# One-core forward pass: row shapes of expert weights, column form of the modulation, and how expert results are stored and summed

**Profiler page.** How to read it: one execution, slowest core, us unless ns; L and a number is a source line. 1 busy time by engine, 2 the same in 40 slices (tenths; PEclk the granted TensorE clock), 3 DMA queues, 4 the chain that set the end, 5 groups by cost and what they waited for, 6 DMA issues and landing times.

```text
span 2201.4 us, 26408 instructions
## 1 busy us (share of the span) xinstructions
PE 2034.7 (92%) x9748; PEld 1688.6 (77%) x9748; DVE 1554.5 (71%) x1719; ACT 1308.7 (59%) x1390; POOL 111.8 (5%) x101
## 2 busy tenths in 40 slices
PE   6998797799999989999999999999999999999687
PEld 4787686678887878787888878787877877787576
DVE  5644673555457678888988888888889854664565
ACT  5444267443444467777777777777776755444243
POOL 0000210000000031000000000000007001000000
PEclk9999899899999999999999999999999999999698
DMA  9753542445555159999999999999999957154100
GB/s 354 237 179 106 172 157 75 153 159 187 192 171 191 59 215 394 360 391 356 381 369 369 387 364 376 371 383 355 379 369 378 353 172 229 51 165 136 39 1 29
DMA packets 236505, 537.23 MB, mean 244 GB/s; under 512 B 12453, under 2 KB 23697, under 8 KB 236305
## 3 DMA queue, kind: packets, MB, share of 16 engines
q1 hardware_dynamic: 225536, 515.80, 65.4%
q10 hardware_dynamic: 9072, 14.14, 1.8%
q0 software_dynamic: 1824, 6.31, 0.8%
HBM read 523.10 MB, written 13.12 MB: 244 GB/s over the span
## 4 chain that ended last, share of the span: by engine, by line
PE 80%; DVE 9%; ACT 6%; issue 4%; DMA 2%; ACTq 0%; DVEq 0%; SPq 0%; POOLq 0%; POOL 0%
PE bank L394 23%; PE bank L396 23%; PE bank L395 23%; DVE WL L944 3%; PE bank L508 2%; ACT WH L940 2%; PE bank L520 1%; PE bank L300 1%; DMA ring<-in_w_ada 1%; PE bank L2291 1%; PE bank L534 1%; PE bank L532 1%; PE bank L530 1%; PE bank L361 1%; ACT XTH L1104 1%
## 5 line engine op out<-in xcount | busy, mean ns | idle before, releaser
L944 DVE TENSOR_TENSOR WL<-ring,WH 128x2048 fp32r<-128x2048 f32 (+1 forms) x487 | 1116.1, 2303 | 367.3 <-ACT WH L940 364.5
L940 ACT ACTIVATE WH<-ring 128x2048 fp32r<-128x2048 f32 (+1 forms) x487 | 928.1, 1910 | 429.0 <-PE bank L396 403.6
L394 PE MATMUL bank<-WH,XTH 128*128 128x512 f32 (+2 forms) x1936 | 761.5, 393 | 30.9 <-DVE XTL L321 7.9
L396 PE MATMUL bank<-WH,XTL 128*128 128x512 f32 (+2 forms) x1936 | 751.0, 388 | 0.0
L395 PE MATMUL bank<-WL,XTH 128*128 128x512 f32 (+2 forms) x1936 | 750.9, 388 | 0.0
L394 PEld LDWEIGHTS bank<-WH,XTH 128*128 128x128 f32 x1936 | 370.8, 192 | 111.7 <-issue 19.2
L396 PEld LDWEIGHTS bank<-WH,XTL 128*128 128x128 f32 x1936 | 369.8, 191 | 74.6
L395 PEld LDWEIGHTS bank<-WL,XTH 128*128 128x128 f32 x1936 | 370.9, 192 | 70.3
L394 PE MATMUL bank<-WH,HTH 128*128 128x512 f32 x588 | 234.3, 398 | 28.2 <-DVE WL L944 19.2
L396 PE MATMUL bank<-WH,HTL 128*128 128x512 f32 x588 | 230.8, 393 | 0.0
L395 PE MATMUL bank<-WL,HTH 128*128 128x512 f32 x588 | 230.7, 392 | 0.0
(11 more groups left out here) (392 smaller groups left out, 1473.5 us busy)
## 6 DMA issues: line engine op xcount, KB each, us to landing
ring<-in_od_we_gate SPq DMA_DIRECT2D x112, 1024.0 KB, 7.0
ring<-in_od_we_up SPq DMA_DIRECT2D x112, 1024.0 KB, 7.3
ring<-in_od_we_down SPq DMA_DIRECT2D x112, 1024.0 KB, 6.9
ring<-in_w_in SPq DMA_DIRECT2D x20, 1024.0 KB, 5.1
ring<-in_fox_w_in SPq DMA_DIRECT2D x16, 1024.0 KB, 5.3
ring<-in_nsa_w_in SPq DMA_DIRECT2D x14, 1024.0 KB, 5.0
ring<-in_w_ada SPq DMA_DIRECT2D x12, 1024.0 KB, 14.1
ring<-in_ev_w_in SPq DMA_DIRECT2D x12, 1024.0 KB, 5.3
```

What stands on the lines that cost most here:

```text
L394: nc.tensor.matmul(out, x[0], wt[0][:, k, :], start=start, stop=False, skip_group_check=check)
L396: return nc.tensor.matmul(out, x[1], wt[0][:, k, :], start=False, stop=stop, skip_group_check=check)
L940: nc.scalar.activation(wh, slot_ap(n, nk, width), ACT.Copy).then_inc(hi_made, 1)
L944: nc.vector.tensor_tensor(wl, slot_ap(n, nk, width), wh.bitcast(F32), ALU.subtract).then_inc(lo_made, 1)
```

**Timings so far.**

- median of three runs: 2201.31 us (2200.31 to 2206.27)
- profiled execution: own time / span: 2203.12 us / 2201.4 us
- granted TensorE clock, mean: 0.964
- busy: TensorE, VectorE, ScalarE, GpSimd: 2034.7, 1554.5, 1308.7, 111.8 us
- chain that ended last, by engine: PE 80%, DVE 9%, ACT 6%, issue 4%, DMA 2%
- DMA, whole span: 537.23 MB, mean 244 GB/s

**Reference program.**

```python
# first block: modulation, then projections, pool and attention branches
mod = c @ w_ada[l] + b_ada[l]                      # (1, 3072), w_ada is 1024 x 3072
shift, scl, gate = jnp.split(mod, 3, axis=-1)
h = rms_norm(x, g_norm[l]) * (1.0 + scl[:, None, :]) + shift[:, None, :]
proj = h @ w_in[l]
...
x = x + gate[:, None, :] * (merged @ w_out[l])
...
# second block, odd layer: 8 experts, 2 per token, 1024 -> 3584 -> 1024
logits = (t @ w_router).astype(F32)
top_val, top_idx = lax.top_k(logits, TOP_K)
gates = jax.nn.softmax(top_val, axis=-1)
combine = jnp.einsum('tk,tke->te', gates, jax.nn.one_hot(top_idx, N_EXPERTS, dtype=F32))
y = jnp.zeros_like(t)
for e in range(N_EXPERTS):
    y = y + combine[:, e:e + 1].astype(t.dtype) * swiglu(t, we_gate[e], we_up[e], we_down[e])
```

**Patch.**

1. Modulation. `c` is held as two columns (high and low part), w_ada comes in rows of 1024 columns, and each product needs two matmuls. The two partial rows are copied out and turned into columns by products with ones, where bias and norm gain are columns too. X is normalised and transposed before the modulation is known; scale and shift are applied to the transposed operand. The gate's third of w_ada moves behind w_in in the stream, and its products stand between two transpose stages after the attention.
2. Experts. Gate and up weights come in rows of 1024 columns for pairs of hidden slices (the seventh slice stays single, 512 columns); the order of silu, multiply, transposes and down products follows the pairs.
3. Results. A tile's result is multiplied by its gates as it leaves PSUM, and the gathering transfers add rows straight to X; GpSimd computes nothing there. The combining matrix becomes 0 or 1.

```diff
-        c_ada = [cols(w["w_ada"], 512 * i, 512) for i in ada_order]
-
+        def ada_chunks(i):
+            return [(chunk(kcols(w["w_ada"], D * i, D, a, 2), 2, D), a, 2) for a in range(0, KD, 2)]
+
+        c_scale, c_shift = ada_chunks(1), ada_chunks(0)
         in1_order = [1024, 1536, 2048, 0, 512, 2560, 3072, 3584, 4096, 4608]
         c_in1 = [cols(w["w_in"], c, 512) for c in in1_order]
+        c_gate1 = ada_chunks(2)
         c_pup, c_aup = rows_of(w["w_pool_up"], 0, 4), rows_of(w["w_attn_up"], 0, 4)
...
+        pairs_ = [(f, min(f + 2, CF)) for f in range(0, CF, 2)]
+        LAST = len(pairs_) - 1
+
+        def pieces(j):
+            return 2 * (pairs_[j][1] - pairs_[j][0])
+
         moe_order = []
-        for f in range(CF):
-            moe_order += [(what, f, i) for what in ("gate", "up") for i in range(2)]
-            if f:
-                moe_order += [("down", f - 1, i) for i in range(2)]
-        moe_order += [("down", CF - 1, i) for i in range(2)]
+        for j, (f0, f1) in enumerate(pairs_):
+            moe_order += [(what, j, i) for what in ("gate", "up") for i in range(pieces(j))]
+            if j:
+                moe_order += [("down", f, i) for f in range(*pairs_[j - 1]) for i in range(2)]
+        moe_order += [("down", f, i) for f in range(*pairs_[LAST]) for i in range(2)]
...
 
 
-            return (2, D) if moe_order[(n - N0) % MOE_CHUNKS][0] == "down" else (4, 512)
+            what, j, _ = moe_order[(n - N0) % MOE_CHUNKS]
+            return (2, D) if what == "down" or pieces(j) == 4 else (4, 512)
...
-                        src = (gate if what == "gate" else up)[e, 512 * half_:512 * half_ + 512, 512 * f:512 * f + 512]
-                        src = src.rearrange("e (k p) n -> p (e k) n", p=128)
+                        nk, width = expert_chunk(n)
+                        src = (gate if what == "gate" else up)[e, 128 * nk * half_:128 * nk * (half_ + 1),
+                                                               1024 * f:1024 * f + width]
+                        src = src.rearrange("e (k p) n -> p (k e) n", p=128)
...
             pool.wait_ge(all_sent, 1)
-            pool.wait_ge(m_selg, 1)
-            for tt in range(TT):
-                for c in range(2):
-                    pool.indirect_dma_start(out=GOT[:, c, tt, :], out_offset=None, in_=rows,
-                                            in_offset=bass.IndirectOffsetOnAxis(ap=ROWS_OUT[:, c, tt:tt + 1], axis=0)
-                                            ).then_inc(got_in, 16)
-            pool.wait_ge(got_in, 64)
-            for tt in range(TT):
-                for c in range(2):
-                    got = GOT[:, c, tt, :]
-                    link_pool(pool, nc.gpsimd.tensor_scalar(got, got, MM[:, tt, 3 - c:4 - c], None, ALU.mult))
-                    nc.gpsimd.tensor_tensor(X[:, tt, :], X[:, tt, :], got, ALU.add).then_inc(got_added, 1)
-                    pool.wait_ge(got_added, 2 * tt + c + 1)
+            for c in range(2):
+                for tt in range(TT):
+                    if c:
+                        pool.wait_ge(got_in[tt], 16)
+                    pool.indirect_dma_start(out=X[:, tt, :], out_offset=None, in_=rows,
+                                            in_offset=bass.IndirectOffsetOnAxis(ap=ROWS_OUT[:, c, tt:tt + 1], axis=0),
+                                            compute_op=ALU.add).then_inc(got_in[tt], 16)
...
-            act.dma_start(B_ADA, t["b_ada"].rearrange("a n -> (a n)").partition_broadcast(128)).then_inc(ada_in, 16)
-            act.dma_start(G_NORM, t["g_norm"].rearrange("a n -> (a n)").partition_broadcast(128)).then_inc(ada_in, 16)
-            act.dma_start(X[:, :, :], t["x"].rearrange("b (t p) n -> p (b t) n", p=128)).then_inc(small_in, 16)
+            act.dma_start(O[0:NVEC_IN, 1, 0:128], t["vec"]).then_inc(vec_in, 16)
+            act.dma_start(O[NVEC_IN:NVEC_IN + 24, 1, 0:128],
+                          t["b_ada"].rearrange("a (r p) -> (a r) p", p=128)).then_inc(vec_in, 16)
+            act.dma_start(O[NVEC_IN + 24:NVEC, 1, 0:128], t["g_norm"].rearrange("a (r p) -> (a r) p", p=128)).then_inc(vec_in, 16)
+            for tt in range(TT):
+                act.dma_start(X[:, tt, :], t["x"].rearrange("b (t p) n -> p (b t) n", p=128)[:, tt, :]).then_inc(ada_in, 16)
+            act.dma_start(GATE_ROWS[2:3, :], t["b_ada"][:, 2 * D:3 * D]).then_inc(small_in, 16)
...
 
             act.wait_ge(vec_set, 1)
-            nc.scalar.activation(C_PARTS[0], C_COLUMNS, ACT.Copy).then_inc(c_hi0, 1)
-            split_until(act, c_ada[1][-1][0] + SPLIT)
+            nc.scalar.activation(C_PARTS[:, :, 0], C, ACT.Copy).then_inc(c_hi0, 1)
+            split_until(act, c_scale[1][0])
             rms_act(act, XN)
-            split_until(act, c_ada[5][-1][0] + SPLIT)
-            T1.act(act)
-            T1.wait(act)
+            for i, chunks in enumerate((c_scale, c_shift)):
+                split_until(act, chunks[-1][0] + SPLIT)
+                used(act, chunks[-1][0])
+                nc.scalar.activation(ADA_ROWS[i][:, 0:512], bank[2 * i][0:2, :], ACT.Copy).then_inc(ada_rows, 1)
+            act.wait_ge(ada_set, 2)
+            for i in range(T1.n):
+                act.wait_ge(turn_ready, T1.b + i + 1)
+                for k in range(2 * i, 2 * i + 2):
+                    last = nc.scalar.activation(XTH[:, k, :], bank[4 + i][:, k % 2 * S:k % 2 * S + S], ACT.Identity,
+                                                bias=SHIFT[:, k:k + 1], scale=SCALE[:, k:k + 1])
+                last.then_inc(turn_act, 1)
...
-            act.wait_ge(h1, 1)
+            act.wait_ge(gate_ps, 1)
+            for half_ in range(2):
+                nc.scalar.activation(GATE[:, 512 * half_:512 * half_ + 512], bank[6 + half_][:, :], ACT.Copy).then_inc(gate_set, 1)
...
                 done = SPLIT
-                for f in range(CF):
-                    last_gate = moe_at["gate", f, 1]
+                for j, (f0, f1) in enumerate(pairs_):
+                    last_gate = moe_at["gate", j, pieces(j) - 1]
                     moe_hi(act, w, range(done, last_gate + SPLIT))
                     done = last_gate + SPLIT
                     act.wait_ge(consumed, w * MOE_CHUNKS + (N0 + last_gate + 1))
-                    nc.scalar.activation(MHID[:, f % 2, 0, :], bank[f % 2 * 2][:, :], ACT.Silu).then_inc(m_silu, 1)
-                    if f >= 1:
-                        hidden_hi(f - 1)
+                    if j:
+                        act.wait_ge(m_mul, w * CF + f0)
+                    for f in range(f0, f1):
+                        nc.scalar.activation(MHID[:, f % 2, 0, :], bank[f % 2][:, :], ACT.Silu).then_inc(m_silu, 1)
+                    if j:
+                        for f in range(*pairs_[j - 1]):
+                            hidden_hi(f)
+                gathered_hi(act, w + 1)
...
             for tt in range(TT):
-                last = nc.vector.scalar_tensor_tensor(out=XN[:, tt, :], in0=X[:, tt, :], scalar=stat[:, tt:tt + 1],
-                                                      in1=GAIN, op0=ALU.mult, op1=ALU.mult)
-            link(dve, last)
-            modulation(2)
-            modulation(3)
-            dve.wait_ge(ada_used, 4)
-            split_until(dve, c_ada[4][-1][0] + SPLIT)
-
-            link(dve, nc.vector.tensor_tensor(O[:, 1, :], XN[:, 1, :], SHIFT, ALU.add))
-            nc.vector.tensor_tensor(O[:, 0, :], XN[:, 0, :], SHIFT, ALU.add).then_inc(h1, 1)
-            modulation(4)
-            modulation(5)
-            T1.dve(dve)
+                nc.vector.tensor_scalar(XN[:, tt, :], X[:, tt, :], stat[:, tt:tt + 1], None, ALU.mult).then_inc(xn_set, 1)
+
+            def ada_row(i, chunks):
+                split_until(dve, chunks[-1][0] + SPLIT)
+                used(dve, chunks[-1][0])
+                nc.vector.tensor_copy(ADA_ROWS[i][:, 512:1024], bank[2 * i + 1][0:2, :]).then_inc(ada_rows, 1)
+
+            ada_row(0, c_scale)
+            split_until(dve, c_shift[2][0])
+            dve.wait_ge(ada_cols, 1)
+            link(dve, nc.vector.scalar_tensor_tensor(out=SCALE, in0=bank[0][:, 0:KD], scalar=1.0, in1=vec_rows("b_ada", 8),
+                                                     op0=ALU.add, op1=ALU.add))
+            nc.vector.tensor_tensor(SCALE, SCALE, vec_rows("g_norm"), ALU.mult).then_inc(ada_set, 1)
+            ada_row(1, c_shift)
+            dve.wait_ge(ada_cols, 2)
+            nc.vector.tensor_tensor(SHIFT, bank[2][:, 0:KD], vec_rows("b_ada"), ALU.add).then_inc(ada_set, 1)
+            dve.wait_ge(ada_set, 2)
+            for i in range(T1.n):
+                dve.wait_ge(turn_act, T1.ba + i + 1)
+                for k in range(2 * i, 2 * i + 2):
+                    last = nc.vector.tensor_scalar(XT1[:, k // 4, k % 4, :], bank[4 + i][:, k % 2 * S:k % 2 * S + S],
+                                                   SCALE[:, k:k + 1], SHIFT[:, k:k + 1], ALU.mult, ALU.add)
+                link(dve, last)
```

(201 more changed lines are left out.)

5 lines of the change are left out of this document (removed).

**Forecast.** The prediction took w_ada's transfers and their VectorE splits to bound the start, and TensorE the expert stage. Its terms, 20 - 10 - 4 + 4 = 10 us gained, gave 2191, rounded to 2190 us, 8 times in 10 between 2172 and 2208.

**After the run.** Change in run time: +2.3%.

| | before | after |
|---|---|---|
| median | 2202.25 us (2200.31 to 2206.27) | 2254.51 us (2250.48 to 2256.88) |
| ratio, with 95% interval | | 1.0234 (1.0222 to 1.0247) |
| span of the profiled execution | 2201.4 us | 2255.1 us |
| granted TensorE clock, mean | 0.964 | 0.952 |
| DMA packets | 236505 | 184063 |

The kernel is 52 us slower, above the predicted range.

A forecast was written before the change was run, and what follows sets the result against it.

The forecast's parts named there:

- Start: Before the first projection product: fewer w_ada chunks and no broadcasts bring it from 66.78 to 46 us, 20 us gained.
- Given back behind the attention: Between the attention's end and the first up-projection product: the gate's 32 matmuls, four splits and a PSUM chain lose 10 us.
- the two terms together: Modulation: 20 us gained before the first projection product, less 10 us given back between the attention and the up-projection.
- Experts: the step that failed: Expert stage: matmuls unchanged with TensorE 99% busy, and 4 us lost to bursts of two hidden tiles on ScalarE.
- 24 bursts of two hidden slices: Expert stage, three in each of eight tiles: four ScalarE passes ahead of a split, 0.2 us each, 4 us lost.
- a full microsecond of stall at each burst: Expert stage, strongest way to the other side: TensorE stalls this long or more, start gains only 12 us; about 2215 us.
- Long rows: Expert stage: longer rows of the weights gain nothing, since the matmuls stay the same and TensorE is 99% busy.
- GpSimd's work gone: Expert stage, mostly its end: GpSimd's multiplies, beside which TensorE does less work, go away; 4 us gained.

**Why the prediction was wrong.**

The forecast was 10 us faster (2190 us); the kernel became 52 us slower (2254.51 us, ratio 1.0234, interval 1.0222 to 1.0247).

**The main cause.** In each of the eight expert tiles the change lets ScalarE make the next tile's operand before it splits the first down-projection chunks of this tile. That pass waits for transposes that TensorE issues behind its last up products. ScalarE's program has the pass ahead of the splits, and in the trace none of them starts before it: ScalarE does nothing for 5.1 us, although the next chunks' splits are what TensorE needs. TensorE then finds no split chunk and stands for 6.0 us. It restarts at the granted clock's lower level, 1.2 GHz: 7 matmuls in three of the eight restarts, and 12 to 14 in the others, start 0.43 us apart and not 0.23, which costs another 1.6 us or some 2.7. With this one order undone, on ScalarE and VectorE, and everything else of the change kept, the kernel took 2193.81 us, 60.7 us less than with it; with this one order brought into the kernel before, on ScalarE alone, and nothing else, it took 2263.2 us, 59.8 us more. Both give about 7.5 us a tile. The period of a tile agrees: 121.0 us before, about 128 after, 120.6 with the order undone. The parts account for it: 6.0 us of idling and 2.1 us of lower clock on average, less the two waits of 0.7 us that TensorE has in each tile before and not after, make 6.7 us, and the period grew by 7.0.

On the clock, the Trainium skill, "TensorE: Matmul & The Clock Gate", section "Why this matters for your kernels", warns that idle gaps between bursts of matmuls send TensorE back to the half clock; by that rule, the trace agrees: after 6.0 us of idling the stretch from 1154 to 1159 us shows a granted clock of 0.50, against 1.00 from 1161 to 1169 us.

**Start: predicted 20 us gained, 14.2 measured.** The mechanism held: fewer chunks ahead of the projection, no broadcasts, transposes under the transfers. The first projection product moved from 66.78 to 52.56 us, not to 46. At 45.4 us VectorE's last split ends. The term left out what hangs behind it: the turn of the modulation's rows into columns through PSUM (a row's copy of 0.6 us, products with ones of 3.3 us) and then the passes that apply scale and shift to the transposed operand, 3 us, together 7.1 us.

**Given back behind the attention: predicted 10 us, right in size.** From the end of the attention's normalisation to the first up-projection product the kernel before takes 7.2 us (201.1 to 208.25) and the kernel after 17.1 (187.2 to 204.34), 10 us more. The up-projection then starts at the lower clock, so at its first result 11.6 us have gone back: 13.9 us of gain at the attention's end (its normalisation at 185.88 us, 199.78 before) are 2.3 us (218.31, 220.65 before). In the profiled execution of the modulation part alone 9.4 us went back by that point. In timed runs that part alone made the kernel 7.7 us faster (ratio 0.9965, interval 0.9953 to 0.9976), against 10 from the two terms together.

**Experts: the step that failed.** In the expert stage the prediction took TensorE's matmuls as unchanged and its 99% busy share as given, and allowed 0.2 us for each of 24 bursts of two hidden slices (that makes 4.8 us; the sum has 4). The bursts cost nothing that can be measured: with the operand pass put back they are all there, and the tile's period is 0.4 us shorter than before. What was not priced was the order of ScalarE's own program. It cost some 60 us. Equal matmuls on a 99% busy engine bound the time from below only; they don't say that the engine still gets its operands in time. Even the way in which the prediction saw the kernel end slower, a full microsecond of stall at each burst and 2215 us (its terms add up to 2219), was another mechanism and too small.

**Long rows: no effect, as predicted.** The packets fell from 236505 to 184063, and with the order undone the expert stage reads 373 GB/s in the window from 1180 to 1300 us, as it did before. What pairs and long rows are worth wasn't run alone. By differences it is about 4 us gained: 11.0 us for everything but the order (ratio 0.995, interval 0.993 to 0.997), less 7.7 for the modulation and with 0.4 lost in how results are stored and summed; the interval allows none.

**GpSimd's work gone: predicted 4 us, measured none.** Weighted results and adding transfers alone, in the kernel before, gave a ratio of 1.0002 (0.9993 to 1.0012). GpSimd's multiplies did slow VectorE's splits beside them, from 2.3 to 3.1 us each, but the adding transfers that replace them make the weights late by 2.5 to 2.8 us for three chunks. The last tile takes 127.0 us with the one and 128.1 with the other, where other tiles take 121. For the slower splits, the Trainium skill, "GPSIMD Engine Reference", section "Specifications", says that GpSimd shares its SBUF interfaces with VectorE; by that, the trace agrees. For the late weights, "DMA: Bandwidth & Descriptors" of the Trainium skill, section "Issuing engines are not separate DMA queues", says that transfers of all issuing engines run interleaved on the same 16 engines; the trace agrees, with weights late while the adding transfers run.

**Some luck in the rest.** With the order undone the kernel comes near the forecast, 2193.81 us against 2190. That is in part luck: the modulation gave 7.7 us in place of 10 and GpSimd's part none in place of 4, and the experts gave about 4 us where 4 lost had been forecast.

**What to carry to other kernels.**

When a change moves a call within one engine's program, ask of the moved piece what it waits for and which work behind it that wait now holds back: here an operand that nobody needed for six chunks held back the chunk that was needed next, and eight such waits of 5 us cost 60 us. Put work for the next tile behind the splits that refill the pipeline, and look for the spot where the chain of waits passes through every engine in turn. Where an engine is 99% busy, test first what can starve it; savings in front of it are small next to that.

**What the runs showed of the hardware.**

- A gap of 6.0 us on TensorE costs more than 6.0 us: the matmuls behind it start 0.43 us apart and not 0.23. The same gap was followed by 7 such matmuls in three tiles and by 12 to 14 in five, 1.6 or some 2.7 us lost on top, and tile periods of 127.4 and 128.5 us follow from that.
- Transfers that add into SBUF take DMA time out of proportion to their bytes. Four of them, 512 KB each, landed 10.2 to 11.1 us after issue, and beside them the 16 engines moved 290 to 308 GB/s at a full busy share, against 388 just before. From 1650 to 1680 us GpSimd's transfers, 2.10 MB in both kernels, took 35.2% of the engines' time where they add and 17.7% where they are plain gathers.
- The same code can be granted different clocks in two executions. In the stage behind the attention, in three stretches of 10 us from 200 us on, the modulation part's code ran at 0.67, 0.98 and 0.83 in the kernel after and at 0.83, 1.00 and 1.00 in the kernel that has this part alone, and there lie some 3 us of difference. The kernel with only the order undone, whose code up to the experts is that of the kernel after, also had 0.83, 1.00 and 1.00, and reached the experts 3.6 us earlier (782.28 us, 785.90). So the gain of a stage read from one trace (4.4 us here) can miss what timed runs give (7.7 us). The first two of these stretches in the kernel after, then with the modulation part alone (start and end, length, busy us of TensorE, its weight loads, VectorE, ScalarE and GpSimd with instruction counts, granted clock, DMA share, GB/s):

```profile
200.00:210.00 10.00, 8.00 (x18) 5.13 (x19) 5.56 (x7) 3.58 (x6) 0.00 (x0) 0.67 0.85 316
210.00:220.00 10.00, 8.27 (x36) 6.52 (x34) 3.98 (x4) 3.55 (x2) 0.00 (x0) 0.98 0.49 145
```

```profile
200.00:210.00 10.00, 8.37 (x25) 5.84 (x26) 5.20 (x7) 3.23 (x5) 0.00 (x0) 0.83 0.86 319
210.00:220.00 10.00, 7.22 (x32) 5.68 (x31) 5.95 (x6) 3.83 (x2) 0.00 (x0) 1.00 0.63 208
```
